# Hybrid decoder layer on 8 cores: new numbers in the tables that order each engine's pieces

## What was changed

Only numbers in `SHIFT` and `LATER` differ, most of them by some tenths, some by several units (one unit is about the time of a tile); entries of all five engines' orders are touched. How pieces are sorted and what a piece does is the same. A few whole lines of the diff, from the parts of the common table, TensorE and VectorE:

```diff
--- before.py
+++ after.py
@@ -560,239 +560,238 @@
         SHIFT = {
...
-            ("amat", 0): -0.1,
...
-            ("m", 0): 0.167, ("m", 1): -0.05,
...
-            ("neu", 0): -0.042, ("neu", 1): 0.024, ("neu", 2): -0.022, ("neu", 3): -0.039, ("neu", 4): -0.121, ("neu", 5): 0.227,
...
+            ("amat", 0): -0.133,
...
+            ("m", 0): 0.162, ("m", 1): -0.05,
...
+            ("neu", 0): -0.043, ("neu", 1): 0.019, ("neu", 2): -0.008, ("neu", 3): -0.038, ("neu", 4): -0.105, ("neu", 5): 0.238,
...
-            ("ups", 0): -0.151, ("ups", 1): 1.179, ("ups", 2): -1.48, ("ups", 3): 0.22,
...
-            ("wi", 0): -4.415, ("wi", 1): 0.355, ("wi", 2): -1.827, ("wi", 3): -0.557, ("wi", 4): 1.478, ("wi", 5): -2.261, ("wi", 6): -0.104, ("wi", 7): -0.904, ("wi", 8): -3.132,
-            ("wl", 0): -3.826, ("wl", 1): -3.442,
...
+            ("sa", 0): 0.091, ("sa", 1): -0.016,
...
+            ("ups", 0): 0.136, ("ups", 1): -0.277, ("ups", 2): -0.525, ("ups", 3): 0.363,
...
+            ("wi", 0): -4.935, ("wi", 1): -6.63, ("wi", 2): 3.476, ("wi", 3): -0.931, ("wi", 4): 1.308, ("wi", 5): -2.316, ("wi", 6): -0.565, ("wi", 7): 0.1, ("wi", 8): -5.482,
+            ("wl", 0): -5.23, ("wl", 1): -8.314,
...
         LATER = {
             "PE": {
...
-                ("amat", 0): 0.041,
+                ("amat", 0): 0.078,
...
-                ("neu", 0): 0.013, ("neu", 1): -0.064, ("neu", 2): -0.005, ("neu", 3): -0.028, ("neu", 4): 0.073, ("neu", 5): -0.144,
...
+                ("neu", 0): -0.076, ("neu", 1): -0.076, ("neu", 2): -0.023, ("neu", 3): 0.016, ("neu", 4): 0.058, ("neu", 5): -0.124,
...
-                ("ups", 0): -0.56, ("ups", 1): -0.265, ("ups", 2): -0.315, ("ups", 3): -0.035,
...
+                ("ups", 0): -1.289, ("ups", 1): -0.637, ("ups", 2): -0.307, ("ups", 3): 0.469,
...
             "DVE": {
...
-                ("amat", 0): 0.094,
+                ("amat", 0): 0.089,
...
-                ("neu", 0): -0.467, ("neu", 1): -0.008, ("neu", 2): -0.051, ("neu", 3): -0.017, ("neu", 4): 0.295, ("neu", 5): -0.094,
...
+                ("neu", 0): -0.467, ("neu", 1): -0.064, ("neu", 2): -0.066, ("neu", 3): -0.033, ("neu", 4): 0.23, ("neu", 5): 0.34,
...
-                ("wi", 0): 0.915, ("wi", 1): -9.198, ("wi", 2): -6.585, ("wi", 3): -1.176, ("wi", 4): -1.703, ("wi", 5): 0.921, ("wi", 6): -0.425, ("wi", 7): -0.527, ("wi", 8): -2.152,
-                ("wl", 0): 1.461, ("wl", 1): -5.323,
...
+                ("wi", 0): 0.956, ("wi", 1): -10.634, ("wi", 2): -10.601, ("wi", 3): -0.005, ("wi", 4): -2.007, ("wi", 5): 0.422, ("wi", 6): -2.034, ("wi", 7): -0.5, ("wi", 8): -2.449,
+                ("wl", 0): 3, ("wl", 1): -2.671,
...
```

More of the change, by code:

```diff
@@ new lines, in build_program @@
+            ("gbn", 0): 0.018,
+            ("gf", 0): 6.244,
+            ("gfin", 0): 0.027,
+            ("gsq", 0): 0.393,
+            ("gvar", 0): -0.033,
+            ("h2", 0): -0.303, ("h2", 1): 0.109, ("h2", 10): 0.958, ("h2", 11): 1.304, ("h2", 12): -0.597, ("h2", 13): -1.175, ("h2", 14): -3.521, ("h2", 15): 0.365, ("h2", 16): -1.119, ("h2", 2): 2.451, ("h2", 3): -0.984, ("h2", 4): 0.648, ("h2", 5): -0.456, ("h2", 6): -0.991, ("h2", 7): -0.998, ("h2", 8): -1.156, ("h2", 9): -0.452,
+            ("kk", 0): -0.015, ("kk", 1): 0.093, ("kk", 2): -0.018, ("kk", 3): -0.037,
@@ new lines, in build_program @@
+            ("neu", 0): -0.043, ("neu", 1): 0.019, ("neu", 2): -0.008, ("neu", 3): -0.038, ("neu", 4): -0.105, ("neu", 5): 0.238,
+            ("norm", 0): -0.012, ("norm", 1): -0.032,
+            ("out", 0): -0.064,
+            ("plt", 0): 0.171,
+            ("pre", 0): 0.049, ("pre", 1): -0.02, ("pre", 2): -0.078, ("pre", 3): 0.158,
+            ("rs", 0): 8.835, ("rs", 1): 6.996, ("rs", 2): 3.979, ("rs", 3): -0.008,
+            ("s_bh", 0): -0.046,
+            ("s_gn", 0): 0.95,
+            ("s_kk", 0): 0.118,
@@ new lines, in build_program @@
+            ("s_lora", 0): 0.411,
+            ("s_norm", 0): -0.396,
+            ("s_out", 0): 0.731,
+            ("s_pmix", 0): 3.568,
+            ("s_pool", 0): 0.343,
+            ("s_sig", 0): 0.62,
+            ("s_st1", 0): -0.423, ("s_st1", 1): -0.174, ("s_st1", 2): -0.293, ("s_st1", 3): 0.021, ("s_st1", 4): -0.366, ("s_st1", 5): -0.324, ("s_st1", 6): -0.859, ("s_st1", 7): 0.964,
+            ("s_st2", 0): 0.09, ("s_st2", 1): -0.261, ("s_st2", 2): 0.11, ("s_st2", 3): -0.299, ("s_st2", 4): 0.602, ("s_st2", 5): 0.308, ("s_st2", 6): -0.47, ("s_st2", 7): 1.665,
@@ new lines, in build_program @@
+            ("s_tok", 0): 0.089, ("s_tok", 1): 0.235, ("s_tok", 2): -0.462, ("s_tok", 3): 0.152, ("s_tok", 4): -0.208,
+            ("s_tr", 0): 0.3,
+            ("s_yT", 0): 0.302,
+            ("s_z", 0): 0.354,
+            ("sa", 0): 0.091, ("sa", 1): -0.016,
+            ("sig", 0): 0.22, ("sig", 1): 0.302, ("sig", 2): 0.013, ("sig", 3): 0.193,
+            ("tr", 0): 0.334,
+            ("ts", 0): 0.023, ("ts", 1): 0.057, ("ts", 10): -0.254, ("ts", 11): -0.082, ("ts", 12): -0.463, ("ts", 13): 0.272, ("ts", 2): -0.471, ("ts", 3): -0.07, ("ts", 4): 0.232, ("ts", 5): -0.129, ("ts", 6): -0.117, ("ts", 7): 0.175, ("ts", 8): -0.199, ("ts", 9): -0.157,
@@ new lines, in build_program @@
+            ("wl", 0): -5.23, ("wl", 1): -8.314,
+            ("wo", 0): 1.125, ("wo", 1): 2.528, ("wo", 2): -0.476, ("wo", 3): -0.359, ("wo", 4): -1.146, ("wo", 5): -0.156, ("wo", 6): -1.663, ("wo", 7): -0.987,
+            ("x", 0): 0.209, ("x", 1): 0.029,
+            ("xl", 0): 2.313, ("xl", 1): -0.326, ("xl", 10): 7.275, ("xl", 11): -0.982, ("xl", 12): -1.607, ("xl", 13): -1.37, ("xl", 14): -4.953, ("xl", 15): 1.611, ("xl", 2): 2.444, ("xl", 3): 0.171, ("xl", 4): -2.508, ("xl", 5): -2.029, ("xl", 6): -1.706, ("xl", 7): -0.731, ("xl", 8): 7.147, ("xl", 9): -6.578,
@@ L618, in build_program @@
+            ("xs", 0): 0.56,
+            ("y", 0): 2.645, ("y", 1): 2.773, ("y", 10): 2.593, ("y", 11): 10.48, ("y", 12): 0.975, ("y", 13): 2.105, ("y", 14): 1.398, ("y", 15): 11.289, ("y", 16): 11.985, ("y", 2): 8.25, ("y", 3): 9.435, ("y", 4): 3.13, ("y", 5): 2.894, ("y", 6): 6.856, ("y", 7): 5.472, ("y", 8): 12.381, ("y", 9): -0.419,
         }
@@ L630, in build_program @@
+                ("gbn", 0): -0.005,
+                ("gfin", 0): 0.058,
                 ("gsq", 0): 3.069,
[L631 to L633 removed]
@@ L643, in build_program @@
+                ("neu", 0): -0.076, ("neu", 1): -0.076, ("neu", 2): -0.023, ("neu", 3): 0.016, ("neu", 4): 0.058, ("neu", 5): -0.124,
+                ("norm", 0): 0.007, ("norm", 1): 0.103,
+                ("plt", 0): -0.043,
                 ("pre", 0): -0.187, ("pre", 1): 0.586, ("pre", 2): -1.567, ("pre", 3): -3.498,
@@ L646, in build_program @@
                 ("s_kk", 0): -1.069,
-                ("s_lora", 0): 0.061,
-                ("s_norm", 0): -0.066,
-                ("s_out", 0): -0.091,
-                ("s_pmix", 0): -0.117,
-                ("s_pool", 0): 0.05,
+                ("s_lora", 0): 0.041,
+                ("s_norm", 0): -0.056,
+                ("s_out", 0): 0.021,
+                ("s_pmix", 0): -0.1,
+                ("s_pool", 0): 0.071,
                 ("s_sig", 0): 0.146,
@@ L658, in build_program @@
+                ("s_tr", 0): 0.101,
+                ("s_yT", 0): -0.016,
                 ("s_z", 0): -0.243,
[L659 to L662 removed]
@@ L665, in build_program @@
-                ("ups", 0): -0.56, ("ups", 1): -0.265, ("ups", 2): -0.315, ("ups", 3): -0.035,
+                ("sa", 0): 0.128, ("sa", 1): 0.045,
+                ("sig", 0): -0.018, ("sig", 1): -0.134, ("sig", 2): -0.104, ("sig", 3): -0.082,
+                ("tr", 0): 0.049,
+                ("ts", 0): -0.097, ("ts", 1): 0.042, ("ts", 10): 0.049, ("ts", 11): 0.078, ("ts", 12): 0.184, ("ts", 13): -0.093, ("ts", 2): 0.124, ("ts", 3): -0.036, ("ts", 4): -0.218, ("ts", 5): 0.186, ("ts", 6): 0.028, ("ts", 7): 0.001, ("ts", 8): 0.026, ("ts", 9): -0.247,
@@ L682, in build_program @@
+                ("gbn", 0): -0.036,
+                ("gfin", 0): 0.018,
                 ("gsq", 0): -1.862,
-                ("gvar", 0): 0.076,
-                ("h2", 0): -0.439, ("h2", 1): -1.011, ("h2", 10): -0.33, ("h2", 11): -0.143, ("h2", 12): 0.371, ("h2", 13): 0.856, ("h2", 14): -0.317, ("h2", 15): -0.512, ("h2", 16): -0.161, ("h2", 2): -0.325, ("h2", 3): 0.562, ("h2", 4): 0.416, ("h2", 5): -0.22, ("h2", 6): -1.404, ("h2", 7): 1.059, ("h2", 8): 0.442, ("h2", 9): -0.135,
+                ("gvar", 0): 0.069,
@@ new lines, in build_program @@
+                ("neu", 0): -0.467, ("neu", 1): -0.064, ("neu", 2): -0.066, ("neu", 3): -0.033, ("neu", 4): 0.23, ("neu", 5): 0.34,
+                ("norm", 0): -0.024, ("norm", 1): 0.083,
+                ("out", 0): -0.043,
+                ("plt", 0): -0.056,
+                ("pre", 0): -0.151, ("pre", 1): 0.133, ("pre", 2): 0.143, ("pre", 3): -0.159,
+                ("rs", 0): 1.216, ("rs", 1): -0.202, ("rs", 2): 1.836, ("rs", 3): 0.634,
```

(69 more changed lines are left out.)

213 lines of the change are left out of this document (73 added, 140 removed).

## The computation

```python
h = _rmsnorm(x, norm1_g)
proj = h @ w_in
pool_out, new_pool = _pool_mixer(proj[..., :POOL_W], pool_buf, pos0, pool_w, pool_scale)
rwkv_out, new_S, new_shift = _rwkv7_mixer(proj[..., POOL_W:], shift_prev, S0, shift_mu, ...)
mix = jnp.concatenate([pool_out, rwkv_out], axis=-1).astype(x.dtype) @ w_out
x = x + mix.astype(x.dtype)
h2 = _rmsnorm(x, norm2_g)
x = x + (jnp.square(jax.nn.relu(h2 @ w_up)) @ w_down).astype(x.dtype)
# inside _rwkv7_mixer, over the tokens:
sa = jnp.einsum('bhvk,bhk->bhv', S, aa_t)
S = S * w_t[:, :, None, :] + sa[..., None] * bb_t[:, :, None, :] + v_t[..., None] * k_t[:, :, None, :]
y_t = jnp.einsum('bhvk,bhk->bhv', S, r_t)
```

## Baseline

| | |
|---|---|
| time before, median of 3 (lowest to highest) | 1038.12 us (1036.39 to 1041.58) |
| profiled execution: its time, and its span | 1037.79 us, 1036.2 us |
| spans of the 8 cores | 1024.8 to 1036.2 us |
| TensorE busy | 928.3 us, 90% |
| VectorE / ScalarE / GpSimd busy | 640.5 / 533.7 / 184.2 us |
| chain that ended last | PE 65%, DVE 10%, issue 8%, DMA 7%, ACT 6% |

### Profiler output for the unedited kernel

How to read it: one execution, slowest core, us unless ns; L and a number is a source line. 1 busy time by engine, 2 the same in 40 slices (tenths; PEclk the granted TensorE clock), 3 DMA queues, 4 the chain that set the end, 5 groups by cost and what they waited for, 6 DMA issues and landing times.

```text
span 1036.2 us, 28798 instructions; the slowest of 8 cores (1024.8 to 1036.2 us)
## 1 busy us (share of the span) xinstructions
PE 928.3 (90%) x11824; PEld 541.6 (52%) x11824; DVE 640.5 (62%) x1306; ACT 533.7 (52%) x1094; POOL 184.2 (18%) x247
## 2 busy tenths in 40 slices
PE   2579689898887999999768999999999999999997
PEld 1355556566564667667454444444454444444443
DVE  3783899789799897979674444434324442323376
ACT  3566968688685878877455332231232113222264
POOL 0330344345236334324010000000000000000000
PEclk9679989899999999999999999999999999999999
DMA  8962321310303221011555562333412311010024
GB/s 242 248 171 68 104 68 57 110 44 23 101 26 111 86 94 43 25 44 54 170 187 178 169 199 65 102 94 120 133 56 68 102 41 53 29 41 21 22 112 175
DMA packets 38315, 99.94 MB, mean 96 GB/s; under 512 B 5372, under 2 KB 15514, under 8 KB 38170
## 3 DMA queue, kind: packets, MB, share of 16 engines
q1 hardware_dynamic: 38186, 98.11, 30.0%
HBM read 78.71 MB, written 19.85 MB: 95 GB/s over the span
## 4 chain that ended last, share of the span: by engine, by line
PE 65%; DVE 10%; issue 8%; DMA 7%; ACT 6%; POOL 2%; SPq 1%; POOLq 0%; DVEq 0%; ACTq 0%
PE ps L1454 21%; PE ps L1434 20%; PE ps L1235 5%; PE ps L1415 4%; PE ps L1192 2%; DMA stgm<-w_up 2%; DMA stgw<-w_in 1%; DVE WIN L1541 1%; PE ps L1328 1%; PE ps L1309 1%; PE ps L1316 1%; DMA stgp<-g_lora_up 1%; PE ps L1394 1%; PE ps L1253 1%; DMA stgm<-w_down 1%
## 5 line engine op out<-in xcount | busy, mean ns | idle before, releaser
L1434 PE MATMUL ps<-H2T,WUP 128*128 128x512 bf16 x1024 | 229.4, 380 | 0.0
L1454 PE MATMUL ps<-WDN,actT 128*128 128x512 bf16 x1024 | 227.5, 379 | 0.9 <-ACT WDN L1789 0.9
L1891 ACT ACTIVATE rl<-ps 128x512 bf16<-128x512 f32 x128 | 74.5, 595 | 256.0 <-PE ps L1434 145.1
L1434 PEld LDWEIGHTS ps<-H2T,WUP 128*128 128x128 bf16 x1024 | 100.1, 98 | 119.9 <-issue 2.2
L1454 PEld LDWEIGHTS ps<-WDN,actT 128*128 128x128 bf16 x1024 | 99.4, 98 | 119.7 <-issue 1.0
L1658 DVE TENSOR_TENSOR actT<-rl 128x512 bf16<-128x512 bf16 x128 | 52.4, 422 | 150.2 <-PE ps L1454 90.6
L1672 DVE SCALAR_TENSOR_TENSOR X<-ps,rs,X 128x512 f32<-128x512 f32 x128 | 92.7, 747 | 80.2 <-PE ps L1454 80.0
L1235 PE MATMUL ps<-hT,WIN 128*128 128x257 bf16 x896 | 126.5, 291 | 17.4 <-DVE WIN L1541 7.9
L1235 PEld LDWEIGHTS ps<-hT,WIN 128*128 128x128 bf16 x896 | 87.2, 103 | 43.6 <-issue 11.8
L1821 ACT ACTIVATE TMP<-ps,pder 128x256 f32<-128x256 f32 x112 | 52.4, 475 | 57.4 <-PE ps L1235 57.4
L1603 DVE TENSOR_TENSOR QB<-ps,QB 128x512 bf16<-128x512 f32 x80 | 54.7, 684 | 15.7 <-PE ps L1328 15.7
(11 more groups left out here) (260 smaller groups left out, 1632.1 us busy)
## 6 DMA issues: line engine op xcount, KB each, us to landing
stgm<-w_up SPq DMA_DIRECT2D x32, 512.0 KB, 4.3
stgm<-w_down SPq DMA_DIRECT2D x32, 512.0 KB, 4.3
stgw<-w_in SPq DMA_DIRECT2D x9, 1024.0 KB, 12.0
xin<-x SPq DMA_DIRECT2D x16, 512.0 KB, 5.8
xo<-x SPq DMA_DIRECT2D x16, 512.0 KB, 4.0
x<-xo SPq DMA_DIRECT2D x16, 512.0 KB, 3.8
X<-x SPq DMA_DIRECT2D x16, 512.0 KB, 6.4
y<-X SPq DMA_DIRECT2D x16, 512.0 KB, 2.7
```

The source lines that it names most:

```text
L1434: o = pe.matmul(pb[:, :], lhsT=WUP[fb % 2][:, c, fc * 128:(fc + 1) * 128], rhs=H2T[g][:, c, :], start=(c == 0), stop=(c == 7))
L1454: o = pe.matmul(pb[:, :], lhsT=actT[:, fc, k * 128:(k + 1) * 128], rhs=WDN[fb % 2][:, fc, dh * 512:(dh + 1) * 512], start=(fc == 0), stop= ...
L1891: act.activation(out=rl[o % 2][:, :], in_=PS[B.bank(p)][:, :], func=AF.Relu)._wait_ge(*PE_UP.at(o, "p")).then_inc(ACT_UP.sem, 1)
```

## On the chip

The kernel now needs 1.1% less time.

The kernel after took 1027.96 us (median of 10 runs, 1024.36 to 1128.61), the kernel before 1038.42 us on the same chip (10 runs, 1036.39 to 1041.58): a ratio of 0.989, 95% interval 0.9868 to 0.9913, some 11 us less. (The highest times are of disturbed executions, which the ratios leave out.) The profiled execution took 1031.91 us; its cores span 1017.9 to 1030.4 us.

A forecast was written before the change was run, and what follows sets the result against it. The prediction took TensorE to bound the kernel, its work unchanged. 1 us from the first 60 us and 4.5 us of idle time from 60 to 590 us sum to 5.5: 1038.1 - 5.5 = 1032.6 us, 8 in 10 within 1025 to 1041.

The forecast's parts named there:

- faster as the likeliest side: Whole kernel: faster by over 0.5% had chance 0.46, within 0.5% 0.38, slower by over 0.5% 0.16.
- Only idle time and the granted clock can give anything, as the work stays.: Whole kernel: only piece order alters, so the span can shrink only by TensorE's idle time and a better granted clock.
- The first 60 us give 1 us.: Start, TensorE idle 34.1 of 60 us mostly over loads and VectorE's weight casts: 1 us less expected.
- TensorE's idle time from 60 to 590 us shrinks by 7%, 4.5 us.: From 60 to 590 us: further order search removes some 7% of 66.7 us of TensorE's idle time, 4.5 us.
- the first Neumann product's waits for LW: Between 60 and 590 us: 6.5 us in 14 places, at most 0.8 us each, named as fillable by small steps.
- The granted clock of 0.96 in 60 to 480 us I leave as it is.: From 60 to 480 us: TensorE's granted clock assumed to stay at 0.96, so no gain counted.
- The sum, 5.5 us.: Whole kernel: 1 us at the start and 4.5 us from 60 to 590 us, 1038.1 to 1032.6 us.
- The MLP from 590 to 980 us gives nothing.: From 590 to 980 us: TensorE is busy throughout at full clock, so the moved "up" and "dn" pieces give nothing.
- A new long wait on the way into the MLP makes it 1047 us.: Into the MLP: in-order queue waits of 4.6 us in two places, nothing won elsewhere: some 9 us longer, 1047 us.

## Afterwards

### Why the prediction was right on the side and the range, and where it missed

The prediction was 1032.6 us, within 1025 to 1041, with faster as the likeliest side. The kernel took 1027.96 us (ratio 0.989, 0.9868 to 0.9913), some 11 us less, where 5.5 were forecast. What made it faster is the new order in the attention stage: between 68 and 581 us it took 11.2 us less (500.3 instead of 511.5 us, the sum of eight stretches). TensorE, which bounds this kernel, got through the same 11,824 matmuls with shorter waits there and with less busy time at half clock. On core 3 the busy time went from 928.3 to 916.5 us and the idle time from 107.9 to 104.7 us, but this bookkeeping does not say which of the two made the gain, as what one gives the other can take. With the old order kept up to 70 us and the new one behind it, half clock fell only from 53.3 to 46.6 us, which is worth 3.4 us at most, and the kernel still took 10.3 us less. So most of the gain is not the clock's.

- *Only idle time and the granted clock can give anything, as the work stays.* Right: the matmuls are the same 11,824, and both altered.
- *The first 60 us give 1 us.* Missed, by little: they gave nothing. Loads and VectorE's casts of w_in hold them in both kernels (18.1% and 17.2% of 80 us before, 18.7% and 16.4% after). Up to VectorE's last projection copy for the first 256 tokens, three traces with the new order took 68.0, 68.3 and 70.1 us, six with the old one 67.0 to 68.1 us.
- *TensorE's idle time from 60 to 590 us shrinks by 7%, 4.5 us.* The size was right: from 68 us to the last output projection it went from 63.4 to 58.8 us, the sum of eight stretches, medians over the cores. It was an estimate of how much and no mechanism, and most of it, 3.9 us, came from one stretch, 68 to 141 us, not from many short waits: the first Neumann product's waits for LW, which it named as what small steps fill, stayed (6.5 to 7.3 us on core 3). Over the whole kernel TensorE idled as long as before, 106.1 and 105.0 us as medians over the cores, because it now idles 4.2 us more in the first 68. With the old order kept for the first 70 us it idled 100.3 us.
- *"The granted clock of 0.96 in 60 to 480 us I leave as it is."* This step failed: the clock got better, though that was worth less than it looks. Busy time at half clock fell from 53 to 39 us (medians over the cores), the mean granted clock over the cores rose from 0.968 to 0.972. Half of these 14.6 us, 7.3 us, is an estimate of the most that it could save, if nothing else bound the work. From 68 to 141 us it saved little: in the kernel before, the core with 3.4 us at half clock there took 72.2 us and the one with 15.6 us took 72.4; and in the run with the old order up to 70 us half clock stayed at 11.6 us (before 11.4) while the stretch fell to 67.1 us. From 258 to 323 us half clock hardly altered, 6.2 and 5.7 us, and the stretch fell by 2.6 us. From 379 to 436 us the clock has a part: with the old order all 8 cores had the same 1.8 us gap, four had a drop to half clock behind it and took 57.4 to 57.6 us, four had none and took 56.0 to 56.4; with the new order the gap there is 1.0 us, no core had the drop, and the median was 55.6. From 491 to 581 us half clock fell by 5.8 us and the time stayed, 90.2 and 90.1 us, but some 20 matmuls more were done in it, so this prices nothing. With two drops removed by useless work in the gaps the time was 1.0013 of before (0.9986 to 1.004). So the two stretches that hold 8.6 of the 11.2 us owe the clock little; how much it made of the rest is open.
- *The sum, 5.5 us.* Half of what was measured: the stage from 60 to 590 us was put at 4.5 us and gave 11.2. In the stretches 68 to 141 and 258 to 323 us the run with the old order up to 70 us won 7.6 us with half clock as before, 6.4 us of it idle time. So what the order can take from the waits was put too low there, and the clock's share, put at nothing, is small there and open in the rest.
- *The MLP from 590 to 980 us gives nothing.* Right: TensorE is busy for 390.00 of 390.00 us in both. The 1.3 us by which the last stretch is shorter are work that moved ahead of its first mark.
- *A new long wait on the way into the MLP makes it 1047 us.* It did not come: the stretch into the MLP took 90.2 and 90.1 us, with TensorE idle for 17.6 and 18.0 us of it.

**The main cause, as far as it is shown.** The cause is the new order of the pieces in the attention stage, which shortens the engines' waits; each stretch was short only where the new order stood in it. With the new order up to 140 us and the old behind it the time was 0.9965 of before (0.9947 to 0.9982; 3.6 us less), with the new order up to 320 us 0.9912 (0.9894 to 0.993; 9.1 us less), and with the old order up to 70 us and the new behind it 0.9901 (0.9884 to 0.9919; 10.3 us less). The largest single stretch, 68 to 141 us, went from 72.3 to 66.3 us, with VectorE's idle time from 23.5 to 19.2 and TensorE's from 14.1 to 10.2. Nine traces agree: in the five with the old order there it took 71.6 to 73.2 us, with 13.3 to 16.1 us of TensorE's idle time and 9.3 to 11.4 us at half clock; in the four with the new order 66.3 to 67.7 us, with 9.6 to 10.2 us of idle time and 6.1 to 6.3 us at half clock in three and 11.6 us in one. That one, with the old order up to 70 us, took 67.1 us. So shorter waits make this gain, with the better clock or without. An account that fits these rows, but that no run here shows, is that VectorE and TensorE hold this loop together, and a wait of one comes back as a wait of the other some 20 us on. The next largest stretch, from 258 to 323 us, took 62.6 instead of 65.2 us, with TensorE's idle time from 10.2 to 8.2. No single move was found that makes the gain. Swapping the one pair of pieces on GpSimd gave a ratio of 0.9993 (0.9975 to 1.0012). Moving two sample-token products behind the projections gave 1.0016 (0.9987 to 1.0044) and left VectorE's waits of 4.8 and 3.1 us at 4.7 and 3.1. Taking over the new arrangement around the transposes alone took away the wait it was meant to (4.3 us between 140 and 450 us), put 7.7 us of waits for another PSUM bank in its place, and made the kernel slower, 1.0062 (1.0038 to 1.0086). So the gain is shown for the new orders of the engines together in a stretch; which engine's order and which of its moves are needed stays open.

### What to carry to other kernels

When TensorE is 90% busy and the change is one of order, look at two things: idle time that can be filled, and busy time at half clock behind gaps. Do not price them by bookkeeping, as idle time can take up what the clock gives back: here busy time fell by 11.8 us on one core and idle time by 3.2, and still the largest stretch won 5.2 of its 6.0 us in a run in which its half clock had not altered. Judge an order by whole stretches between marks that stand for the same work, on the engine that bounds the kernel too, and by putting the new order into one part of the kernel at a time; here 3.6 us less came with it up to 140 us, 9.1 us less with it up to 320 us. A local rearrangement lifted out of its order is a new order: it can clear the wait it aims at and open a longer one for a PSUM bank, so look at the bank waits of all three engines before believing in it.

### What the runs showed of the hardware

An idle gap of TensorE as short as 1.8 us was followed by 3.4 us at a granted clock of 0.50, 1.2 instead of 2.4 GHz: with the kernel before, on core 1, the gap from 181.3 to 183.2 us by half clock from 184.1 to 187.5 us. With useless matmuls in the gap, some 1.5 us of them, the granted clock stayed at 1.00 there. With the local arrangement around the transposes, gaps of 1.5 us were followed by it too, at tile 11 (in the stretch from 379 to 436 us) on five of eight cores; behind the gap of 1.0 us that the kernel after has in the same stretch no core had it. It is not one to one: at the same 1.8 us gap of tile 11 four cores of the kernel before had the drop and four had not. The Trainium skill ("TensorE: Matmul & The Clock Gate", section "A second HAM failure mode: psum-queue depth-cycling") reports of another kernel that frequent short idling of TensorE between groups of matmuls, as PSUM banks are cycled, made its clock go back and forth between the two levels. This trace agrees, with a gap of 1.8 us for a bank and 3.4 us at half clock behind it.

That gap of tile 11 prices a drop, as the cores run one program and have the same gap there. A stretch of 3.4 us at half clock would cost 1.7 us if TensorE alone set the pace. In four kernels with the old order and that gap, the one before among them, the stretch of 57 us took 56.0 to 56.5 us on cores without the drop and, with it, 57.1 to 57.7: about 1.1 us. Elsewhere a drop costs less: from 68 to 141 us of the kernel before, cores with 3.4 and 15.6 us at half clock took 72.2 and 72.4 us.
